# Turning the rows of x1 to channels by DMA transposes for twelve of sixteen tiles

## The edit

For tiles 0 to 11, one DMA in SyncE's queue, `dma_start_transpose`, writes the turned `x1b` straight to `x1T`. TensorE's eight transposes and ScalarE's copy of these tiles go. SyncE issues the transpose of tile t behind the load of x for tile t + 1, once the cast is done; the gate product and the cast of the next tile wait for the DMA's semaphore. Tiles 12 to 15 stay as they were.

```diff
+        d_x1T = [sem("d_x1T%d" % i) for i in range(2)]
...
+            def x1_turned(t):
+
+                sp.wait_ge(a_x1b, t + 1)
+                if t >= 2:
+                    sp.wait_ge(p_gt, 2 * (t - 1))
+                if t == 0:
+
+                    sp.wait_ge(g_oT, 32)
+                sp.dma_start_transpose(out=x1T[t % 2], in_=x1b).then_inc(d_x1T[t % 2], 16)
...
                 sp.dma_start(out=xC(t), in_=x_d[t * 128:(t + 1) * 128, :]).then_inc(d_xc[t % 2], 16)
+                if t >= 1:
+                    x1_turned(t - 1)
...
                 sp.dma_start(out=xC(t), in_=x_d[t * 128:(t + 1) * 128, :]).then_inc(d_xl[t - 12], 16)
+                if t == 12:
+                    x1_turned(11)
...
                 if t >= 1:
-                    act.wait_ge(p_xtr, t)
+                    act.wait_ge(d_x1T[(t - 1) % 2], 16 * ((t - 1) // 2 + 1))
                 act.activation(out=x1b, in_=xC(t), func=AF.Copy).then_inc(a_x1b, 1)
...
                 if t >= 1:
-                    copy_x1T(t - 1)
                     e_squares(t - 1, ne)
...
-            copy_x1T(11)
             e_squares(11, ne)
...
-                if cols is not None:
-                    x1_cols(cols)
                 pe.wait_ge(a_za, n + 1)
...
-                pe.wait_ge(a_x1T, t + 1)
+                if t < 12:
+                    pe.wait_ge(d_x1T[t % 2], 16 * (t // 2 + 1))
+                else:
+                    pe.wait_ge(a_x1T, t - 11)
...
-                    if t == 1:
-                        x1_cols(0)
                     e_proj(t - 1, ne)
...
-                unit(9 + 2 * t, False, t if t >= 1 else None)
+                unit(9 + 2 * t, False)
```

More of the change, by code:

```diff
@@ L742, in cast_x1_halves @@
                     act.wait_ge(v_x1, 2 * (t - 12) + hf + 1)
-                    if hf == 0:
-                        act.wait_ge(p_xtr, t)
+                    if hf == 0 and t == 12:
+                        act.wait_ge(d_x1T[11 % 2], 16 * 6)
+                    elif hf == 0:
+                        act.wait_ge(p_xtr, t - 12)
                     ins = act.activation(out=x1b[:, hs], in_=xC(t)[:, hs], func=AF.Copy)
@@ L748, in copy_x1T @@
             def copy_x1T(t):
-                act.wait_ge(p_xtr, t + 1)
-                if t >= 2:
-                    act.wait_ge(p_gt, 2 * (t - 1))
+                act.wait_ge(p_xtr, t - 11)
+                act.wait_ge(p_gt, 2 * (t - 1))
                 act.activation(out=x1T[t % 2], in_=bankb(7).rearrange("p (k c) -> p k c", k=8),
@@ L1316, in x1_cols @@
                 pe.wait_ge(a_x1b, t + 1)
-                if t >= 1:
-                    pe.wait_ge(a_x1T, t)
+                if t > 12:
+                    pe.wait_ge(a_x1T, t - 12)
                 else:
@@ L1324, in x1_cols, with unit @@
                 ins.then_inc(p_xtr, 1)
-            def unit(n, after_v, cols=None, first=True, rest=True):
+            def unit(n, after_v, first=True, rest=True):
                 s, fb = divmod(n, 8)
```

## The computation

```python
h = rms_norm(x, norm_pre)
proj = h @ w_in                      # q, k, v, gates of both branches, zA, zB
o_a, o_b = ...                       # two recurrences, normed per head and gated
y = sigmoid(zA) * (o_a @ w_branch_a) + sigmoid(zB) * (o_b @ w_branch_b)
y = y @ w_out
x = x + rms_norm(y, norm_post)       # x1, the rows that the change turns
e = rms_norm(p @ w_ple, norm_ple)
x = x + sigmoid(x @ w_ple_gate) * e
```

## Where the time went without the edit

| | |
|---|---|
| time, median of 3 runs | 646.02 us (644.59 to 646.52) |
| profiled execution, its own time | 644.49 us |
| span of its slowest core, by the trace | 642.9 us (8 cores: 638.5 to 642.9) |
| TensorE (PE) busy | 577.1 us, 90% of the span |
| weight loads (PEld) | 267.8 us, 42% |
| ScalarE (ACT) | 362.7 us, 56% |
| VectorE (DVE) | 354.8 us, 55% |
| GpSimd (POOL) | 252.1 us, 39% |
| chain that ended last | PE 65%, DVE 11%, DMA 8%, issue 7%, ACT 5% |
| PE in the stretch 484.30 to 502.88 us (one pass) | 18.48 of 18.58 us, granted clock 1.00 |

### Profiler output for the unedited kernel

One profiled execution on the slowest core, in us unless ns is written; L12 is line 12 of the kernel. 1 busy time (PEld: TensorE's weight loads), 2 busy tenths in 40 slices (PEclk: granted clock), 3 DMA queues, 4 the chain that ended last, 5 costly groups with the idle time before them and its releaser, 6 DMA issues.

```text
span 642.9 us, 11022 instructions; the slowest of 8 cores (638.5 to 642.9 us)
## 1 busy us (share of the span) xinstructions
PE 577.1 (90%) x3040; PEld 267.8 (42%) x3100; DVE 354.8 (55%) x589; ACT 362.7 (56%) x601; POOL 252.1 (39%) x240
## 2 busy tenths in 40 slices
PE   2857778897879999999999998999999999999896
PEld 0313334443434444444444443444444444444443
DVE  0339587796865756565633333435454444545476
ACT  5334878765675878777744254444444445444464
POOL 3004246346634577575543143332332334242200
PEclk9978779998898999999999999999999999999999
DMA  6997010003800049520083083111211021121033
GB/s 164 149 233 255 9 43 25 1 1 50 149 1 2 2 65 167 164 66 2 2 126 71 35 156 87 51 67 67 83 65 67 25 59 67 67 99 66 1 115 116
DMA packets 13050, 48.84 MB, mean 76 GB/s; under 512 B 1840, under 2 KB 1984, under 8 KB 11456
## 3 DMA queue, kind: packets, MB, share of 16 engines
q0 software_dynamic: 3632, 17.38, 16.8%
q1 hardware_dynamic: 9360, 30.75, 14.2%
HBM read 57.11 MB, written 8.39 MB: 102 GB/s over the span
## 4 chain that ended last, share of the span: by engine, by line
PE 65%; DVE 11%; DMA 8%; issue 7%; ACT 5%; POOL 2%; DVEq 1%; SPq 0%; ACTq 0%; POOLq 0%
PE bank L1090 45%; PE bank L1121 13%; DVE cE L846 3%; DMA xC<-x 3%; DMA xT<-xT 3%; DMA WAq<-w_A 2%; DVE hT L810 2%; PE bank L1178 1%; DVE Gst L893 1%; ACT hT L490 1%; PE bank L1322 1%; PE bank L1138 1%; PE bank L1164 1%; PE bank L1184 1%; DVE tg L1046 1%
## 5 line engine op out<-in xcount | busy, mean ns | idle before, releaser
L373 POOL TENSOR_TENSOR ypT<-ta,tb 128x512 bf16<-128x512 f32 x32 | 40.6, 1268 | 85.9 <-DVE tb L975 85.9
L308 POOL TENSOR_TENSOR lf<-cE 128x512 f32<-128x512 f32 x24 | 25.1, 1046 | 105.0 <-DVE cE L846 105.0
L972 DVE TENSOR_TENSOR ta<-ta,bank 128x512 f32<-128x512 f32 x32 | 22.0, 687 | 72.4 <-PE bank L1090 67.5
L1090 PE MATMUL bank<-hT,Wzb 128*128 128x512 bf16 x251 | 60.2, 379 | 0.3
L1090 PE MATMUL bank<-hT,Wza 128*128 128x512 bf16 x251 | 59.9, 379 | 0.5 <-issue 0.3
L1090 PE MATMUL bank<-Wout,ypT 128*128 128x512 bf16 x251 | 57.6, 379 | 1.9 <-POOL ypT L373 1.6
L1090 PE MATMUL bank<-Wg,x1T 128*128 128x512 bf16 x247 | 57.1, 379 | 1.2 <-ACT x1T L752 0.7
L456 POOL TENSOR_TENSOR sty<-sty,nhalf 128x1 f32<-128x1 f32 x16 | 8.8, 550 | 88.1 <-DVE sty L1005 88.1
L870 DVE COPY kt<-bank 128x512 bf16<-128x512 bf16 (+1 forms) x31 | 10.9, 353 | 51.6 <-PE bank L1149 51.6
L1090 PEld LDWEIGHTS bank<-Wout,ypT 128*128 128x128 bf16 x256 | 24.8, 98 | 31.6 <-issue 2.4
L713 ACT ACTIVATE junk_y<-bank 128x512 bf16<-128x512 f32 x32 | 19.1, 597 | 33.4 <-PE bank L1090 33.0
(11 more groups left out here) (150 smaller groups left out, 1264.3 us busy)
## 6 DMA issues: line engine op xcount, KB each, us to landing
xT<-xT SPq DMA_DIRECT2D x16, 512.0 KB, 9.3
xC<-x SPq DMA_DIRECT2D x16, 512.0 KB, 4.0
out<-yo SPq DMA_DIRECT2D x12, 512.0 KB, 2.9
stage<-w_ab SPq DMA_DIRECT2D x8, 512.0 KB, 4.4
Wza<-w_z POOLq DMA_DIRECT2D x2, 1024.0 KB, 17.7
Wzb<-w_z POOLq DMA_DIRECT2D x2, 1024.0 KB, 24.1
Wout<-w_out POOLq DMA_DIRECT2D x2, 1024.0 KB, 14.2
Wg<-w_g POOLq DMA_DIRECT2D x2, 1024.0 KB, 18.9
```

The lines of the kernel that those rows point to most:

```text
L308: pool.tensor_tensor(out=lf[e].rearrange("p (t i) -> p t i", t=4), in0=c4, in1=c4[:, :, 63:64].to_broadcast([128, 4, 128]), op=ALU.subtrac ...
L373: pool.tensor_tensor(out=ypT[s % 2][:, fb, :], in0=ta[n % 2], in1=tb[n % 2], op=ALU.add).then_inc(g_yp, 1)
L972: dve.tensor_tensor(out=ta[n % 2], in0=ta[n % 2], in1=bankf(unit_bank(n, 2)), op=ALU.mult).then_inc(v_ya, 1)
L1090: ins = pe.matmul(out, lhsT=l, rhs=r, start=(i == 0), stop=(i == n - 1))
```

## Forecast, written ahead of the run

The prediction took TensorE alone to bound the kernel where the change acts; 646 us plus 10 us of waits for the DMA less 6 us of removed transposes gave 650 us. It predicted 651 us, range 638 to 682.

## Measured

The kernel needs nearly the same time, 0.39% less.

The changed kernel takes 643.22 us (median of 20 runs; 641.08 at the fastest) beside 645.37 us for the kernel before (20 runs). The ratio, which leaves out the slow runs (three of 692 to 724 us of the changed kernel, one of 655 us of the kernel before), is 0.9961 with a 95% interval of 0.9949 to 0.9974: some 2.5 us (0.4%) faster, where 651 us had been forecast. The profiled execution took 641.82 us, the span of its slowest core is 640.3 us.

What follows compares the result with a forecast made beforehand.

Steps and rivals of the forecast that it cites:

- What bounds the stage: Where the change acts, TensorE alone: from 480 to 505 us the chain is matmuls and transposes, 0.05 us of issue between.
- The saving: Eight TensorE transposes gone from each of twelve tiles, 0.45 us of chain or about 0.6 us each: 5 to 7 us.
- the 2 us that were feared: Extra wait of TensorE at the first tile, about 2 us more than the others because its slack is shorter.
- The time until TensorE needs the result: From the end of the x1b cast, 500.95 us, to the gate matmuls, near 504.9 without transposes: about 3.9 us.
- The landing: DMA transpose of x1b into x1T, expected slower than a plain 256 KB store (2.1 us): 5 us with issue.
- 646 + 10 - 6: Forecast sum of 650 us: 646, plus waits of some 8 us and about 2 us at the first tile, less saving.
- the limit of 3.9 us: Time the DMA has between the cast and the gate projection, semaphore to semaphore, before TensorE waits.
- the rows that it rested on: Measured transfers, issue to landing: a plain 256 KB store 2.1 us, a 512 KB load 4.0 us.
- One microsecond more for tiles 8 to 11: The DMA has about 1 us more before TensorE waits there, since another projection stands between.
- The strongest other side: The transpose lands within 3.9 us, nothing waits, the full saving stands: 640 us; chance of a faster kernel 0.36.

## Looking back

### Why the prediction was wrong

The main cause of the measured outcome: the change takes 0.45 us of TensorE out of each of eleven passes, 4.9 us, in a stretch where TensorE alone sets the pace, and the DMA that replaces it normally lands 0.4 to 0.7 us before the gate product that needs it starts. About 2 us come back as waits, because two to four of the twelve transposes on each core run beside a load of engine code and land up to 2 us late. With the transposes of tiles 2 to 11 left out altogether, the ratio to the kernel before was 0.9935; the change itself reached 0.9961.

**What bounds the stage: right.** The prediction held that only TensorE counts here. With TensorE's transposes put back while ScalarE stayed free of the copy, undisturbed passes returned from 18.13 to 18.58 us, and the kernel took 1.0016 of the time before.

**The saving: 4.9 us, just under the 5 to 7 us forecast.** These came from 0.45 us of the chain and 0.6 us between matmul groups, for each of twelve tiles. The chain's figure was the true one: 18.58 to 18.13, 19.44 to 18.99, 24.70 to 24.26, eleven times. The span of 0.6 us counted the overlap of a matmul's end with the next one's start. The first tile gave nothing: TensorE waits there for the landing (0.8 to 1.2 us on five cores) as it had waited for ScalarE's copy (0.7 to 0.9 us), and not the 2 us that were feared.

**The time until TensorE needs the result: right for tiles 1 to 7, in part by luck.** The sum gave 3.9 us from the end of the cast; the changed trace has 500.53 to 504.40, 3.87 us. The pass that it was read from lacks one of its 16 gate matmul records, so that its gate product seemed to start 0.2 us too late, and 0.6 us were taken off for the transposes and not 0.45; the two errors nearly cancel. The sum also left out that the first matmul starts 0.24 us behind a landing that it waits for (449.77 to 450.01 us), so TensorE loses time from 3.6 us on.

**The landing: the step that failed.** The prediction took the transpose to be slower than a plain store and estimated 5 us, semaphore to semaphore. It took 3.2: 0.12 us until the issue, then 3.04 to 3.29 us until landing, of which SyncE's issue is 1.22. A plain 256 KB store took 2.1 us in the kernel before, so it was slower, by 1 us and not by 3. With that one term the sum changes sign, from 646 + 10 - 6 to 646 - 6. The estimate lay above the limit of 3.9 us, and the rows that it rested on allowed 2.1 to 4.0; the likeliest case was set at a number that no row bore out.

That a landing beyond the limit costs TensorE's time was right: with a second transpose ahead, so that the real one landed 4.6 to 4.8 us behind the end of the cast in most passes, the kernel took 656.08 us beside 646.59. The prediction's sum would have fallen short there. At 4.7 us it has 0.8 us in each of eight tiles and 2 us in the first, less 6 us saved, or some 648 us. The run has waits of about 1 us in tiles 8 to 10 too, a wait of 1.7 to 2.1 us where a code load ran beside the transposes, and on four cores, the slowest among them, a granted clock of 0.50 behind that wait, which made the next pass 1.7 us longer than on the other cores.

The Trainium skill has a price for the transpose by DMA, in "VectorE: DVE Perf Modes", section The three transpose paths: 1309 ns for a 128x128 block of bf16, beside 390 ns on TensorE. As an estimate from that page alone, eight blocks one after another would be 10.5 us; the trace has 3.1 us for all eight in one instruction, issue and landing included, so the price of one block is not to be multiplied here.

**One microsecond more for tiles 8 to 11: wrong.** The extra projection between the two units was expected to give the DMA more time. In the changed trace the cast of tile 8 ends at 537.89 and its gate product starts at 541.52: 3.63 us, less than the others have. The extra projection's squares stand ahead of the cast in ScalarE's order, so the cast moved later too. The kernel before had it already: from the end of the cast to the gate product it took 4.3 us at tiles 2 to 7 and 4.1 us at tiles 8 to 10. The order in the timeline of the changed kernel, 531 to 545 us:

```profile
535.42 0.60 ACT L742 ACTIVATE junk_e<-bank 128x512 bf16<-128x512 f32 x1 [1.67 <-PE bank L1104]
...
536.25 0.60 ACT L742 ACTIVATE junk_e<-bank 128x512 bf16<-128x512 f32 x1
...
536.84 1.05 ACT L752 ACTIVATE x1b<-xC 128x1024 bf16<-128x1024 f32 x1
...
538.01 1.22 SPq L270 DMA_TRANSPOSE x1T<-x1b  x1
```

Only tile 11 has real slack: on one core its cast ended at 588.70 and its gate product started at 597.60, and a landing of 4.79 us cost it nothing.

**The strongest other side, 640 us if the transpose lands in time: the right mechanism.** It named a full saving with no waits. What it missed are the late landings: on the slowest core of the changed kernel, 4.60 us at tile 3 made a pass of 19.23 instead of 18.13 us, and 3.73 us at tile 9 one of 19.45 instead of 18.99.

**What makes them late.** All 22 late landings of the changed kernel, out of 96, have a packet of a code queue in their window from issue to landing; those without one take 3.04 to 3.18 us. When 127 more waits were put ahead of TensorE's first instruction and nothing else was changed, tiles 3, 6 and 7 landed in 3.04 to 3.08 us, and tiles 1 and 9, or 5 and 9, took 3.46 to 5.42 us, once more beside code packets. So the code fetch is the cause and not the tile's work, its data or its place. It does not always delay: 11 landings of 3.04 to 3.29 us had a code packet in their window too. That kernel was not clearly faster than the one before (ratio 0.9986, up to 1.0002), since the fetches met other tiles. In it one landing of 3.58 us at tile 11 had no code packet beside it and stays unexplained. The Trainium skill says, in "Runtime: NRT & Kernel Launch", section Instruction fetch mechanics, that each sequencer refills its code through a DMA queue of its own in 16 KiB blocks of 256 instructions, and that this is mostly hidden. For TensorE the trace agrees on the block: 7,027 instructions, weight loads and waits included, over 27 packets of 16 KB on queue q8 are 260 each. For the other engines it does not: there is one more code queue, q14, with 29 packets of 8 KB beside their 3,840 instructions. Hidden the fetch was for TensorE, whose chain on the slowest core ran for 104.20 us in one piece (from 450.01 us) over four packets of q8, and not for a transfer beside it.

### What to carry to other kernels

Where an in-order engine sets the pace, compare the landing of a new DMA with the time between its input's last write and its first use, and take the landing from the nearest measured transfer, not from a feeling that an unusual one must be far slower. If the landing fits by less than a microsecond, count on some that don't: here 0.2 to 0.5 us of room (0.4 to 0.7 us until the gate product, less the 0.24 us from a landing to the first matmul) turned a possible 4.2 us into 2.5. And look at the order of every engine that feeds the transfer before granting it extra slack: the extra matmul ahead of the use had its own work on ScalarE, ahead of the source.

### What the runs showed of the hardware that was not expected

- One DMA transpose of 128x1024 bf16 in SBUF moved as 1,056 packets in about 1.4 us, at 185 to 232 GB/s while in full flow; issue took 1.22 us and landing 3.1 us.
- Code packets of 16 KB, under way for 0.9 to 1.7 us and begun 1.5 to 2.8 us behind the issue, delayed 14 transposes of the changed kernel by 1.2 to 2 us; two that began 2.57 and 2.94 us behind it delayed none. The window at 445.17 us shows a stop until the packet ends and then a slow remainder, as if one DMA engine had been held up and worked off its share alone; which engine carried what the trace does not show, and the window at 557.00 us, beside a packet of 8 KB, has another shape, with half of the transfer held back. How a code packet holds up a transfer stays open.
- In the changed kernel an 8 KB packet that began 1.2 to 1.9 us behind the issue delayed the landing by 0.3 to 1.0 us, and one that began 2.4 us or more behind it by 0.2 at most. With TensorE's transposes put back, one that began 2.22 us behind it went with a landing of 4.44 us.
- A wait can cost more than its length. With TensorE's transposes put back, TensorE waited 2.18 us for a late landing of tile 0 on one core; its granted clock then was 0.50 from 394.6 to 398.0 us, and sixteen gate matmuls took 5.30 us and not 3.61.
